# Two serial mixers of a hybrid layer put into one loop: a GLA head and a pair of attention heads per iteration

### Which function is being tuned?

```python
ak, av, gk, gv, lrf, lrb, aq, gq, go, ga, gg = jnp.split(hx @ w_in, IN_OFFSETS, axis=-1)
...
qx = apply_rope(rms_norm_2(split_heads(aq, N_Q_HEADS, HEAD_DIM), q_norm), cos, sin)
...
attn_x = gqa_attention(qx, jnp.concatenate([kx, kc], axis=1), jnp.concatenate([vx, vc], axis=1))
...
gfc = gla_log_decay(lrf_c, w_gk_fwd, b_gk_fwd)
...
def step(state, inp):                       # gla_chunked, in chunks
    b = jnp.cumsum(gc, axis=2)
    o_inter = jnp.einsum('bhid,bhde->bhie', qc * jnp.exp(b), state)
    ...
    o = o_inter + jnp.einsum('bhij,bhje->bhie', a, vc)
    state = jnp.exp(b_last[:, :, 0, :])[..., None] * state + ...
...
def branch_merge(attn, gla, gate_a, gate_g, w_br_attn, w_br_gla, w_out):
    y = jax.nn.sigmoid(gate_a) * (attn @ w_br_attn) + jax.nn.sigmoid(gate_g) * (gla @ w_br_gla)
    return y @ w_out
```

### Which lines change?

One loop of four iterations replaces the two loops. Iteration i holds GLA head i and the attention's query pair i, and on every engine the instructions of the two are interleaved by hand, chunk by chunk and level by level; the keys and values of the attention come ahead of it. All four iterations are unrolled. The attention's output product is made per chunk instead of per head.

Space for it: `x` goes to DRAM when the phase begins and its room holds states and transposed probabilities; the low parts of the phase's weight units are written over the raw weights (so a unit is fetched only when the unit two before it was used), and their old room holds attention tiles; each finished tile of either output goes to DRAM. After the phase both outputs and `x` are read back. Scores have one PSUM buffer instead of two.

Apart from that, all weights of the kernel are laid out in the input as `units`, one contiguous block per unit, so the DMA reads 4 KB rows where it read rows of 512 bytes or 1 KB.

```diff
+            def unit(u, n=FULL):
+                if U_LR + 2 <= u.base < U_D:
+                    sp.wait_ge(pe_done, (u - 1).v)
                 else:
...
+                    wait(sp, lo_done, u - 1)
+                w = ins["units"][bass.ds(u.v, 1), :, 0:n].rearrange("a p n -> p (a n)")
+                for half in (slice(0, n // 2), slice(n // 2, n)):
+                    sp.dma_start(W_RAW[u.slot][:, half], w[:, half]).then_inc(landed[u.slot], 16)
...
+            sp.wait_ge(at_stored, 16 * NQ)
             sp.wait_ge(o_done, 2 * GH_)
...
+            sp.dma_start(A_RAW[:], AT_HOME).then_inc(a_back, 16)
+            sp.wait_ge(o_stored, 16 * 2 * GH_)
+            sp.dma_start(L_RAW[:], O_HOME).then_inc(l_back, 16)
+            sp.wait_ge(x_stored, 16)
+            sp.dma_start(X[:], X_HOME).then_inc(in_landed[0], 16)
...
+            def scores(i, n):                                   # TensorE
+                m, c = n // 4, n % 4
+                pe.wait_ge(q_made, 2 * i + 2)
+                if n > 0:
+                    pe.wait_ge(p_exp, 8 * i + n)
...
+            for i in range(GH_):                                # TensorE's order
+                gk_gq(i)
+                gate_z(i, 0)
...
+                gate_z(i, 1)
...
+                own_scores(i)
+                queries(i)
+                gv(i, 0)
+                query_turns(i)
+                gv(i, 1)
+                gv(i, 2)
+                gv(i, 3)
+                scores(i, 0)
+                gv(i, 4)
+                scores(i, 1)
+                turn(i, 0)
+                gv(i, 5)
+                attend(i, 0)
+                level(i, 0)
+                kd_turns(i, 0)
+                scores(i, 2)
+                turn(i, 1)
+                state_steps(i, 0)
...
+                attend(i, 3)
+                level(i, 3)
+                scores(i, 5)
+                turn(i, 4)
+                go(i, 1)
...
+                out_products(i)
+                attend(i, 7)
+                out_squares(i)
+                out_scales(i)
...
+            for i in range(GH_):                                # VectorE's order
+                u = U_G + 4 * i
+                kq_out(i)
...
+                split_lo(at(u + 1))
+                gate_min(i, 0)
+                gate_min(i, 1)
...
+                decayed(i, 0)
+                decayed(i, 1)
+                own_scores(i)
...
+                q_out(i)
+                split_lo(at(u + 2))
+                q_scale(i)
+                q_turned(i, 0)
+                q_turned(i, 1)
...
+                attended(i, 3)
+                level_d(i, 4)
+                level_out(i, 3)
+                level_k(i, 4)
+                normalise(i, 4)
+                row_max(i, 5)
```

More of the change, by code:

```diff
@@ L263, in build @@
[L263 to L270, removed]
@@ L461, in _ @@
             sp.dma_start(KEEP[:], ins["t_keep"]).then_inc(tab2_landed, 16)
[L462 to L473, removed]
-                    unit(u + 2, KD, DV, w2[:, :, bass.ds((hd.times(DV) + C_GO).v, DV)])
@@ L489, in _ @@
-            each(sp, 4, 0, 2, lambda j: unit(j + U_WO, KD, 2 * P, w_o[:, :, bass.ds(j.times(2 * P).v, 2 * P)]))
-            w_m1 = ins["w_mlp1_2"][0].rearrange("(k p) m -> p k m", p=P)
-            w_m2 = ins["w_mlp2_2"][0].rearrange("(k p) m -> p k m", p=P)
-            def quarter(q):
-                for j in range(4):
-                    unit(q.times(8) + (U_MLP + j), KD, 2 * P, w_m1[:, :, bass.ds((q.times(D) + 2 * P * j).v, 2 * P)])
-                for j in range(4):
-                    unit(q.times(8) + (U_MLP + 4 + j), KD, 2 * P,
-                         w_m2[:, bass.ds(q.times(KD).v, KD), 2 * P * j:2 * P * (j + 1)])
+            sp.dma_start(COS[:], ins["t_cos"]).then_inc(tab2_landed, 16)
@@ new lines, in _, with gate_weights @@
+            sp.dma_start(SIN[:], ins["t_sin"]).then_inc(tab2_landed, 16)
+            sp.dma_start(PERM[:], ins["t_perm"]).then_inc(tab2_landed, 16)
+            def gate_weights(i):
+                if i == 0:
+                    sp.wait_ge(wgk_zero, 1)
+                else:
+                    sp.wait_ge(z_made, 2 * i)
+                for d, name in enumerate(("w_gk_fwd_2", "w_gk_bwd_2")):
+                    sp.dma_start(W_GK[RANK * d:RANK * (d + 1), d, :], ins[name][0][:, DK * i:DK * (i + 1)]).then_inc(wgk_landed, 16)
@@ new lines, in _ @@
+            unit(at(U_V))
+            gate_weights(0)
+            unit(at(U_K))
+            for i in range(GH_):
+                if i > 0:
+                    gate_weights(i)
+                for n in range(4):
+                    unit(at(U_G + 4 * i + n))
+            sp.wait_ge(pe_done, U_D)
+            unit(at(U_D))
+            unit(at(U_D + 1))
+            sp.wait_ge(at_stored, 16 * NQ)
+            sp.wait_ge(o_done, 2 * GH_)
+            sp.dma_start(A_RAW[:], AT_HOME).then_inc(a_back, 16)
@@ new lines, in _ @@
+            sp.wait_ge(o_stored, 16 * 2 * GH_)
+            sp.dma_start(L_RAW[:], O_HOME).then_inc(l_back, 16)
+            sp.wait_ge(x_stored, 16)
+            sp.dma_start(X[:], X_HOME).then_inc(in_landed[0], 16)
+            with sp.Fori(2, KD + 1) as i:
+                unit(At(U_D - 2, i, 2))
+                unit(At(U_D - 1, i, 2))
+            each(sp, 4, 0, 2, lambda j: unit(j + U_WO))
+            def quarter(q):
+                for j in range(8):
+                    unit(q.times(8) + (U_MLP + j))
@@ L789, in _, with keys, gate_in @@
-            act.wait_ge(at_made, NQ)
+            def keys():
+                act.wait_ge(k_raw, 1)
+                for h in range(NKV):
+                    nc.scalar.activation(K_SQ[:, h, :], K_RAW[:, h, :], ACT.Square).then_inc(k_sq, 1)
+                act.wait_ge(k_ms, 1)
+                nc.scalar.activation(STAT[:, 0:12], BANK[7][:, 0:12], ACT.Sqrt, bias=EPS_C[:]).then_inc(q_rt, 1)
+            def gate_in(i, d):
+                act.wait_ge(z_made, 2 * i + d + 1)
+                if i > 0:
+                    act.wait_ge(st_made, 8 * i)
+                bias = vec(("b_gk_fwd_2", "b_gk_bwd_2")[d], i)
+                nc.scalar.activation(T1[d][:], WIDE[2 - 2 * d], ACT.Identity, bias=bias).then_inc(z_out, 1)
@@ new lines, in out_gate, with out_squares @@
+            def out_gate(i):
+                act.wait_ge(pe_done, U_G + 4 * i + 4)
+                nc.scalar.activation(SG[0][:], BANK[0][:], ACT.Silu)
+                nc.scalar.activation(SG[1][:], BANK[1][:], ACT.Silu).then_inc(sg_made, 1)
+            def out_squares(i):
+                act.wait_ge(o_mm, i + 1)
+                for e in range(2):
+                    nc.scalar.copy(O_N[e], BANK[e][:])
+                for e in range(2):
+                    nc.scalar.activation(O_SQ[e], BANK[e][:], ACT.Square).then_inc(o_sq, 1)
@@ new lines, in _ @@
+            split_hi(at(U_V))
+            split_hi(at(U_K))
+            split_hi(at(U_G))
+            keys()
+            for i in range(GH_):
+                u = U_G + 4 * i
+                gate_in(i, 0)
+                gate_in(i, 1)
+                split_hi(at(u + 1))
+                gate_exp(i, 0)
+                gate_exp(i, 1)
+                gate_ln(i, 0)
+                gate_ln(i, 1)
+                decay(i, 0)
+                decay(i, 1)
+                q_squares(i)
+                split_hi(at(u + 2))
+                q_root(i)
+                exp_p(i, 0)
+                level(i, 0)
+                exp_p(i, 1)
+                copy_pt(i, 0)
+                split_hi(at(u + 3))
+                kd_turned(i, 0)
+                level(i, 1)
+                exp_p(i, 2)
+                copy_pt(i, 1)
+                level(i, 2)
+                kd_turned(i, 1)
+                exp_p(i, 3)
+                copy_pt(i, 2)
+                level(i, 3)
+                exp_p(i, 4)
+                copy_pt(i, 3)
+                level(i, 4)
+                exp_p(i, 5)
+                copy_pt(i, 4)
+                level(i, 5)
+                exp_p(i, 6)
+                copy_pt(i, 5)
+                level(i, 6)
+                exp_p(i, 7)
+                copy_pt(i, 6)
+                if i + 1 < GH_:
+                    split_hi(at(u + 4))
+                out_gate(i)
+                copy_pt(i, 7)
+                out_squares(i)
+                out_root(i)
@@ new lines, in values, with keys @@
+            def values():
+                dve.wait_ge(pe_done, U_V + 1)
+                for n in range(3):
+                    last = nc.vector.tensor_copy(VA[:, 2 * n:2 * n + 2, :].rearrange("p a e -> p (a e)"), BANK[n])
+                last.then_inc(evac_done, 1)
+            def keys():
+                dve.wait_ge(x_stored, 16)
+                dve.wait_ge(pe_done, U_K + 1)
+                for h in range(NKV):
+                    nc.vector.tensor_copy(K_RAW[:, h, 0:T], BANK[4 + h])
+                nc.vector.tensor_copy(K_RAW[:, :, T:TA], BANK[6].rearrange("p (h t) -> p h t", h=2)).then_inc(k_raw, 1)
+                dve.wait_ge(k_raw, 1)
```

(266 more changed lines are left out.)

856 lines of the change are left out of this document (361 added, 495 removed).

### What did one profiled run look like?

One profiled execution on the slowest core, in us unless ns is written; L12 is line 12 of the kernel. 1 busy time (PEld: TensorE's weight loads), 2 busy tenths in 40 slices (PEclk: granted clock), 3 DMA queues, 4 the chain that ended last, 5 costly groups with the idle time before them and its releaser, 6 DMA issues.

```text
span 3216.1 us, 33509 instructions
## 1 busy us (share of the span) xinstructions
PE 2888.4 (90%) x12806; PEld 2360.9 (73%) x12806; DVE 1545.1 (48%) x2040; ACT 854.1 (27%) x905; POOL 66.4 (2%) x134
## 2 busy tenths in 40 slices
PE   4999979999999999999999877788566679999999
PEld 3888868888788887878888666677444458778887
DVE  5636456455563845456344445444333342354434
ACT  3212232121321222132233233332122243332221
POOL 0100000000000000000000000000000000000000
PEclk9999979999999999999999777877777789999999
DMA  7746416455363642336342200101000013323232
GB/s 245 243 117 208 132 39 209 131 182 168 109 228 110 217 130 79 105 98 217 106 137 73 67 27 27 40 27 34 26 14 13 13 31 99 92 71 100 91 104 79
DMA packets 418460, 340.73 MB, mean 106 GB/s; under 512 B 11200, under 2 KB 399808, under 8 KB 410048
## 3 DMA queue, kind: packets, MB, share of 16 engines
q1 hardware_dynamic: 400080, 243.76, 26.0%
q0 software_dynamic: 17856, 94.94, 8.0%
q10 hardware_dynamic: 432, 0.75, 0.1%
HBM read 337.31 MB, written 2.10 MB: 106 GB/s over the span
## 4 chain that ended last, share of the span: by engine, by line
PE 86%; DVE 8%; issue 2%; ACT 2%; SPq 1%; DMA 0%; DVEq 0%; ACTq 0%
PE ps L1455 23%; PE ps L1456 23%; PE ps L1457 23%; PE ps L1591 3%; PE ps L1593 3%; PE ps L1592 2%; PE ps L1766 2%; PE ps L1756 1%; DVE gla_kql L1227 1%; SPq L411 1%; DVE stat L1348 1%; DVE gla_el L1212 1%; PE ps L1647 0%; DVE attn_p L1358 0%; PE ps L1731 0%
## 5 line engine op out<-in xcount | busy, mean ns | idle before, releaser
L1455 PE MATMUL ps<-h_hi,w_hi 128*128 128x512 f32 x2256 | 897.0, 398 | 43.8 <-DVE h_lo L969 16.5
L1456 PE MATMUL ps<-h_lo,w_hi 128*128 128x512 f32 x2256 | 890.9, 395 | 0.0
L1457 PE MATMUL ps<-h_hi,w_lo 128*128 128x512 f32 x2256 | 889.3, 394 | 0.0
L833 DVE TENSOR_TENSOR w_lo<-w_raw,w_hi 128x2048 fp32r<-128x2048 f32 (+1 forms) x240 | 504.7, 2103 | 200.9 <-ACT w_hi L548 200.5
L548 ACT CAST w_hi<-w_raw 128x2048 fp32r<-128x2048 f32 (+1 forms) x240 | 421.9, 1758 | 585.1 <-PE ps L1457 537.2
L1455 PEld LDWEIGHTS ps<-h_hi,w_hi 128*128 128x128 f32 x2256 | 432.2, 192 | 155.5 <-issue 62.7
L1457 PEld LDWEIGHTS ps<-h_hi,w_lo 128*128 128x128 f32 x2256 | 431.6, 191 | 91.6
L1456 PEld LDWEIGHTS ps<-h_lo,w_hi 128*128 128x128 f32 x2256 | 432.0, 191 | 91.0 <-issue 1.6
L1455 PE MATMUL ps<-g_hi,w_hi 128*128 128x512 f32 x960 | 373.5, 389 | 0.0
L1457 PE MATMUL ps<-g_hi,w_lo 128*128 128x512 f32 x960 | 373.4, 389 | 0.0
L1456 PE MATMUL ps<-g_lo,w_hi 128*128 128x512 f32 x960 | 373.4, 389 | 0.0
(11 more groups left out here) (283 smaller groups left out, 2617.9 us busy)
## 6 DMA issues: line engine op xcount, KB each, us to landing
w_raw<-in_ffn_w_in SPq DMA_DIRECT2D x176, 512.0 KB, 5.1
ada<-in_ada_t POOLq DMA_DIRECT2D x56, 1024.0 KB, 7.0
ada<-in_ada_t POOLq DMA_DIRECT2D x64, 512.0 KB, 5.3
w_raw<-in_w_mlp SPq DMA_DIRECT2D x64, 512.0 KB, 4.3
w_raw<-in_w_in SPq DMA_DIRECT2D x52, 512.0 KB, 4.7
w_raw<-in_ffn_w_out SPq DMA_DIRECT2D x64, 384.0 KB, 4.1
w_raw<-in_ffn_w_out SPq DMA_DIRECT2D x64, 320.0 KB, 3.3
w_raw<-in_conv_w_in SPq DMA_DIRECT2D x24, 512.0 KB, 4.4
```

Of the source, the lines that this page charges most:

```text
L833: nc.vector.tensor_tensor(W_LO[u.slot][:, 0:n], W_RAW[u.slot][:, 0:n], W_HI[u.slot][:, 0:n].bitcast(F32), ALU.subtract).then_inc(lo_done, 1)
L1455: pe.matmul(dst, hi[:, k, c], rhs_hi(k), start=(k == 0), stop=False)
L1456: pe.matmul(dst, hi[:, k, c], rhs_lo(k), start=False, stop=False)
L1457: last = pe.matmul(dst, lo[:, k, c], rhs_hi(k), start=False, stop=(k == kt - 1))
```

### How fast was the old version?

| | |
|---|---|
| time, median of 3 runs | 3215.36 us (3212.3 to 3216.6) |
| the profiled execution: its time, its span | 3217.78 us, 3216.1 us |
| TensorE busy | 2888.4 us, 90% of the span |
| VectorE busy | 1545.1 us, 48% |
| ScalarE busy | 854.1 us, 27% |
| mean granted TensorE clock | 0.925 |
| HBM read | 337.31 MB, 106 GB/s over the span |
| chain that ended last | TensorE 86%, VectorE 8%, issue 2%, ScalarE 2% |

### Did it help?

Run time went down by 2.7%.

| | before | after |
|---|---|---|
| time, median of 4 runs each | 3213.88 us (3212.3 to 3216.6) | 3123.86 us (3117.96 to 3125.59) |
| ratio | | 0.9729 (95% interval 0.971 to 0.9748) |
| profiled span | 3216.1 us | 3116.3 us |
| TensorE busy | 2888.4 us | 2834.1 us |
| VectorE busy | 1545.1 us | 1542.6 us |

The change saves 90 us, little more than half of the 165 us forecast: 3050 us was 74 us too low, and 3123.9 us lies 4 us above the stated range. The page's slices of the kernel after, TensorE's busy share and granted clock in tenths: the trough is one piece now, shorter, at eight tenths of clock where the old one had sevens, and still a trough.

A forecast was written before the change was run, and what follows sets the result against it. TensorE was taken as the limit: four iterations at 150 us, 45 first products, 10 key rotation and 20 read-back make 675 us against 840 in the mixers, 165 us off. Forecast 3050 us, between 2975 and 3120 us.

The forecast's parts named there:

- TensorE's gaps in the mixers could be filled: In the mixers, short waits inside one chain (45.6 us normalised probabilities, 38.4 us level factors) can take the other mixer's independent work.
- the weight blocks change little: Contiguous weight blocks, whole kernel: little change, since streaming is hidden wherever TensorE is full; no size given.
- About 20 us for reading the outputs back: Cost of reading outputs back after the mixers, 20 us within the 675 us sum.
- An iteration of 150 us, 125 of work and 25 exposed: Each of four loop iterations: about 125 us of TensorE work at full clock plus an estimated 25 us staying exposed.
- 840 us for the mixers before: Mixers of the kernel before, about 1790 to 2630 us: 840 us, against which the new 675 us was set.
- The 136 ns for a product of 256 columns: Full-clock TensorE price in the iteration's work sum: 30/220 = 136 ns per 256-column product.
- 1.54 us for six transposes: TensorE price of six transposes in the iteration's work sum: 1.54 us.
- The low parts of the weights, queued behind the decays: Second and third weight unit's low parts queue behind the decays on VectorE; part of the 25 us exposed per iteration.
- The single score buffer: In each iteration it ties scores to the exponential; part of the estimated 25 us exposed.
- so it isn't the limit: VectorE in an iteration: some 52 us from a head and 25 from a unit, so not the limit.
- the clock would still fall at times: TensorE's clock in the loop still falls at times; part of the estimated 25 us exposed per iteration.
- two chains locked to each other: Hand-made order makes chains wait on each other: iteration 110 + 83 us or more, 3240 us total; chance of slower 0.04.

### Why was the prediction half right?

**The main cause of the outcome.** The change takes 90 us off (3213.9 to 3123.9 us): the two mixers, woven into one loop, went from 828 to 720 us in the traces. It would have taken some 75 us more but for one thing in the new order: VectorE reaches each chunk's softmax normalisation only after the copy of the previous chunk's product and a complete level step of the GLA head. TensorE waits 94.9 us for it, 32 times. With nothing changed but the place of that one operation in VectorE's stream the kernel took 3048.6 us. With the low part of the value projection's weights formed earlier as well it took 3020.3 us, less than the 3050 us forecast: these two places in the order cost 104 us, more than the 74 us by which the forecast was low.

**That TensorE's gaps in the mixers could be filled: right.** TensorE's idle time there fell from 220.1 to 163.0 us and its busy time from 608 to 557 us, the clock going from 0.78 to 0.84 on average; the mixers take 719.9 us against 828.4 us.

**That the weight blocks change little: right.** Alone in the kernel before they gave 3203.5 us against 3205.4 us.

**About 20 us for reading the outputs back: right.** From the first matmul behind the mixers to the end the kernel takes 612.9 us against 595.0 us, 18 us more. In the trace, the last GLA tile goes out to DRAM (9.5 us from issue to landing) and both outputs come back (the second in 7.7 us), with TensorE waiting 11.2 us. The forecast gave no working for its 20 us.

**An iteration of 150 us, 125 of work and 25 exposed: the step that failed.** The first iteration took 180 us in the trace and the others 162 to 167 us, 676 us together where 610 were forecast with the rotation of the keys: 66 of the 74 us by which the forecast was low. Of the other terms, the saving was counted from 840 us for the mixers before, which took 828 us, and the first products took 36 us instead of 45. The term that was mis-sized is the exposed one. Idle time alone is 38.5 us in the iteration read, and the other 128.8 us include matmuls at the low clock: with the two waits below moved out of the way an iteration took 140 us, 22.6 of them idle, so the work at full clock is at most 117 us. That is 50 us exposed or slowed, twice the estimate, and a work term that was at least 8 us too high, which hid a part of it.

Two prices in the forecast would account for about that much of the work term. The 136 ns for a product of 256 columns came from a stretch of 30 us that holds 182 of these and 38 of 512 columns; with 226 ns for the longer ones, a 256-column product takes 118 ns, and an iteration has 192 of them, 3.5 us less. And 1.54 us for six transposes is their time at the low clock; at the high one they took 0.87 us, which is 5 us less over the eight chunks of an iteration.

**What was named as exposed.** The low parts of the weights, queued behind the decays: right for the value projection's unit, 6.2 us in that iteration; with this split moved ahead of the decays the kernel took 3092.3 us, 32 us less. The single score buffer: no wait for it shows, TensorE's scores never wait for the exponential in the trace of the kernel after. What was missed is the biggest, 23.7 us: the forecast added up VectorE's work, 52 and 25 us (77.6 us were measured), and took the rest of an iteration as room, "so it isn't the limit". An engine half idle can still be late, if the instruction that somebody waits for stands behind one that waits itself. VectorE waited 6.5 us for a product of TensorE, while the exponentials that it had to normalise for TensorE's next transposes lay ready for 9.2 us.

This is what the Trainium skill states in "PSUM — Partial Sum Buffer", section "Engine vs sequencer instructions": the queues of ScalarE, VectorE and GpSimd are strict FIFO. The trace of the kernel after agrees: for the 6.5 us in which VectorE's copy waited, VectorE ran nothing else, though the normalisation behind it had its operands for the last 5.4 of them.

**That the clock would still fall at times: right, and dearer than thought.** Behind a gap of 2.81 us the 512-column matmuls started 430 ns apart for two microseconds and then 230 ns apart, the lower and the higher of the two levels. With 16 matmuls whose result is never read put into each of the 32 gaps the kernel took 3080.4 us, 43 us less although TensorE did 512 matmuls more; the mean clock of an iteration rose from 0.84 to 0.92.

The Trainium skill, "TensorE: Matmul & The Clock Gate", Part 1, calls the throttled clock the default and activity what releases it, and gives 426.7 ns and 215.7 ns from start to start for 512 columns at the two levels. The trace agrees with the first figure (1.28 us for three starts behind the gap, 427 ns each); at the high level it doesn't quite, these float32 passes start 226 to 230 ns apart.

**The slower outcome that was feared, two chains locked to each other,** did happen in part: it is the wait described above. It ate 75 of the 103 us that interleaving chunks with levels is worth. With chunks and levels in series again and the normalisations early, all else as changed, the kernel took 3152.0 us; interleaved as changed 3123.9 us; interleaved with early normalisation 3048.6 us.

**Left open.** Against that kernel in series, interleaving chunks with levels brings 28 of the change's 90 us. How the remaining 60 us or so divide among overlapped projections, the unrolled loop and keys and values ahead of it was not tried apart. The kernels compared here were timed in sets whose kernel before ranged from 3205.4 to 3213.9 us, so such differences are uncertain by up to some 8 us.

### What carries over to other kernels?

When two dependent chains are woven into one stream per engine, sums of busy time per engine don't give the length of a step: go through each in-order stream and look for a ready instruction behind one that waits for another engine, and put what the bottleneck engine waits for first. After such a change, read the wait of the bottleneck engine by who released it, then that engine's own wait just before: here it pointed at one line, and moving it was worth nearly as much as the rewrite. A gap on TensorE can be paid twice, as idle time and in slow matmuls behind it, so closing one may bring more than its length: moving the normalisation took 20.3 us off an iteration, 11.3 us of idle time and 9.0 us of busy time.

### What did the runs show of the hardware that was not expected?

Matmuls whose result is never read, put into TensorE's gaps, made the kernel faster: 32 times 16 products of 256 columns, 2.07 us each set, took 43 us off, the time falling from 3123.9 to 3080.4 us. And the weight stream is indifferent to the size of its rows here: 418460 packets or 90780, 0.9988 of the time (0.997 to 1.0007).
